# Hybrid decoder trunk: half-width attention levels, and mean, variance and activation of the convolution branch at other places among gate B's projections

## The chip, the cores and the metric

One Trainium2 chip, of which the kernel uses one core. The metric is the time of one execution in microseconds (us), lower is better. TensorE (PE) multiplies, VectorE (DVE) and ScalarE (ACT) do the elementwise work, GpSimd (POOL) a few side jobs, and SyncE (SP) issues the transfers of the weights.

## The reference

Two layers over 256 prompt tokens and 8 sample tokens, d = 1024, all in float32. What matters here is the mixer half of a layer:

```python
z = h @ w_in[l]
zq, zf, zi, zg, za, zb, gate_a, gate_b = split(z)
# branch A: gated linear recurrence, 8 heads of 128, exact per token
S_t = diag(f_t) S_{t-1} + k_t v_t^T ;  o_t = S_t^T q_t
y_a = (rms(o) * g * silu(zg)) @ w_hg_out[l]
# branch B
u = za * sigmoid(zb)
v = causal_depthwise_conv(u, width 31)
v = silu(layernorm(v, over channels) * ln_g + ln_b)
y_b = v @ w_conv_out[l]
x = x + g1 * ((sigmoid(gate_a) * y_a + sigmoid(gate_b) * y_b) @ w_o[l])
h2 = rmsnorm(x) * (1 + sc2) + sh2
x = x + g2 * (swiglu(h2) on layer 0, top-2-of-8 experts on layer 1)
```

## The kernel before

Everything is kept feature-major: a tensor of 1024 x 264 (256 prompt tokens and 8 sample tokens) is 8 tiles of 128 partitions x 264 columns. A projection of one tile is 8 float32 matmuls of 128x128 weights on 264 columns, which the trace shows as 16 instructions. Weights stream from memory in slots of 1 MB (two projections each) through a ring of 6; SP refills a buffer of the ring once TensorE has started on a later slot. Results go to seven PSUM banks in rotation, in the fixed order that `psum_order()` writes out; TensorE waits before a use until the bank's last use has been read.

Each engine runs its own program in written order, and they meet by semaphores. In the mixer TensorE walks the list REST of 32 projections: zb and za in turns (r = 0 to 15), then g (16 to 23) and gate A (24 to 31). Between two of them it does stages of the recurrence (STAGES).

The attention inside a chunk of 128 tokens is built in eight levels. Level 0 is the diagonal. Level n = 1 to 7 splits the chunk into blocks of 2m tokens, m = 64, 32, ..., 1, and takes the pairs with the key in a block's first half and the query in its second. Per level DVE makes exponents for both halves (L1573, L1574), ACT takes the exponential (L1012), DVE multiplies by keys and queries into X0 or X1 (L1586, L1587), TensorE multiplies X by itself for 16 pairs of head and chunk (16 matmuls of 128x128, four banks), and DVE copies what the level's mask keeps into `attb` (L1625, COPY_PREDICATED, one for each bank). Level n stands behind za's tile n. Behind the last one come the decayed keys: exponent L1633, product L1640, then the transposes `kt` on TensorE (L637), which wait for that product.

The convolution is 31 taps for each of 8 tiles on DVE (L1606 for the first tap, L1609 for the others), dealt out between the other work by CONV_STEPS: 8 taps behind r = 7 to 14, 5 and 3 behind 15 and 16, and so on. What is left is done behind the `ya` projections, the last 22 taps behind the eighth. Then `done(s_cv)` lets TensorE take the mean over channels (`mu`, a sum by a matmul with ones, as long as a projection).

The tail of the mixer, on TensorE: ya 0 to 7, gate B's tiles gb 0 and 1, `mu`, gb 2 and 3, `var`, gb 4 to 7, yb 0 to 7, wo 0 to 7, then the sum of squares of the next norm (`n2`). On DVE: subtract the mean (L1727), multiply by the root (L1729), multiply each yb by its gate (L1734), add (L1737); then for each wo tile the residual (L1475 to L1482). On ACT: the sigmoid of each gb (L1182), the copy of the mean (L1185), the squares (L1189), Ln and Exp for the root (L952, L958), and the activation SiLU of branch B for 8 tiles (L1196), all behind gb 7, with one signal at their end; yb 0 waits for it.

In layer 0 three weight slots of the feed-forward part are split into a rounded high half (ACT, `split_high`, L989) and the rest (DVE, `split_low`, L1444) among the wo tiles. ACT squares x behind each residual (L963).

Of the kernel before, what the change touches and what calls it, by code (L numbers as in the profile page):

```python
# [21 lines left out]
P = 128  # L22
D = 1024
KT = D // P
TP = 256
TS = 8
T = TP + TS
# [33 lines left out]
CONV_STEPS = [0] * 8 + [8] * 7 + [5, 3, 4, 8] + [9] * 3 + [6] * 8 + [3, 8]  # L61
STAGE_BANKS = {"att": 4, "vt": 4, "kt": 4, "s0": 2, "o": 4, "s1": 2, "kvs": 1, "kv": 4, "os": 1, "ot": 1, "hn": 1, "hs": 1}
MU_AFTER, VAR_AFTER = 1, 3
MROWS = 32
# [55 lines left out]
def psum_order():  # L120

    out = []
    for l in range(LAYERS):
        out.append(("n1", l))
        out += [(g, l, t) for g in ("f", "q", "i") for t in range(KT)]
        for r, (g, t) in enumerate(REST):
            out.append((g, l, t))
            for stage in STAGES.get(r, ()):
                out += [(stage[0], l) + stage[1:] + (b,) for b in range(STAGE_BANKS[stage[0]])]
        out += [("ya", l, t) for t in range(KT)]  # L130
# [57 lines left out]
def trunk_kernel(nc, x_in, c_in, par_in, stream_in, moe_in, sh_in, sc_in,  # L188
# [6 lines left out]
    with ctx:  # L195
# [246 lines left out]
        def squares_of(norm):  # L442
# [61 lines left out]
        def _(pe):  # L504
# [3 lines left out]
            def mm(out, lhsT, rhs, start=True, stop=True):  # L508
                return nc.tensor.matmul(out, lhsT, rhs, start=start, stop=stop)  # L509
# [44 lines left out]

            def project(name, src, tiles_ready=None):

                ps = open_use(name)
                for k in range(KT):
                    if tiles_ready is not None:
                        pe.wait_ge(s_h, tiles_ready + k)  # L560
                    ins = weight_mm(ps[:, 0:T], src[:, k, :], k == 0, k == KT - 1)
                ins.then_inc(psum_full, 1)
# [77 lines left out]
            def levels(l, n):  # L640
                if n == 0:
                    pe.wait_ge(s_fg, l + 1)
                    pe.wait_ge(s_qv, l + 1)
                else:
                    pe.wait_ge(s_xl, 7 * l + n)
                for b in range(4):
                    ps = open_use(("att", l, n, b))
                    for s in range(4):
                        hd, c = divmod(4 * b + s, NCH)
# [98 lines left out]
            for l in range(LAYERS):  # L748
# [187 lines left out]
        def _(act):  # L936
# [194 lines left out]
            for l in range(LAYERS):  # L1131
# [47 lines left out]
                for t in range(KT):  # L1179
# [10 lines left out]
                    if t == VAR_AFTER:  # L1190
                        inverse_root(("var", l), row[:, 1, :], s_rstd)
                own_read(("gb", l, KT - 1))
                act.sem_inc(s_sgr, 1)
                act.wait_ge(s_lnn, l + 1)
                for t in range(KT):
                    ins = act.activation(SBZ[:, t, :], SBZ[:, t, :], ACT.Silu, bias=par_of("lnb", l)[:, t:t + 1],  # L1196
                                         scale=par_of("lng", l)[:, t:t + 1])
                ins.then_inc(s_yb, 1)
                act.wait_ge(s_mix, l + 1)
# [197 lines left out]
        def _(dve):  # L1397
# [136 lines left out]
            for l in range(LAYERS):  # L1534
# [41 lines left out]
                def level_operands(n):  # L1576
# [5 lines left out]
                    if n >= 3:  # L1582

                        dve.wait_ge(psum_full, USE[("att", l, n - 2, 3)] + 1)
                    dve.wait_ge(s_exp, 8 * l + n)
# [30 lines left out]
                def levels(n, l=l):  # L1616

                    if 1 <= n < 7:
                        level_exponents(n + 1)
                    for b in range(4):  # L1620
                        name = ("att", l, n, b)
                        ps = await_use(dve, name)
                        if n > 0:
                            own_read(("att", l, n - 1, b))
                        ins = dve.copy_predicated(attb[:, 4 * b:4 * b + 4, :], bc(masks[:, n, :], 1, [P, 4, P]),  # L1625
                                                  ps[:, :].rearrange("p (a n) -> p a n", a=4))
                        freed(ins, name)
# [386 lines left out]
```

## Time and profile before

| | us |
|---|---|
| median of 3 runs | 1983.47 |
| lowest and highest | 1983.42, 1986.92 |
| profiled execution, its own time | 1983.56 |
| span of that execution in the trace | 1981.8 |
| granted TensorE clock, mean (1 is 2.4 GHz) | 0.972 |
| busy: PE, DVE, ACT, POOL | 1859.7, 1386.5, 977.8, 49.7 |

All times of rows are us from the span's start. The time of an execution is 1.8 us more than its span. Layer 0's mixer runs to about 470 us, layer 1's from about 698 to 1110, the experts take the rest. A MATMUL row's own length includes the time in the pipeline, so the pace is read from start to start.

### The profile page before, as it was taken

How to read it: one execution, taken by the hardware profiler on the slowest of the kernel's cores; microseconds unless marked ns; L12 is line 12 of the kernel's file. 1: busy time of each engine (PE TensorE's matmuls, PEld its weight loads, DVE VectorE, ACT ScalarE, POOL GpSimd, SP SyncE). 2: the span in 40 equal slices, each digit the busy share in tenths (PEclk: the TensorE clock that was granted, in tenths of full speed). 3: DMA queues.
4: the chain of work that ended last, by engine and by line, in shares of the span. 5: the costliest groups of instructions: out<-in, count | busy, mean ns of one | idle time of the engine just before them, and what ended most of it. 6: DMA issues, size and time to landing. Idle time of an engine off the chain costs nothing.

```text
span 1981.8 us, 28014 instructions
## 1 busy us (share of the span) xinstructions
PE 1859.7 (94%) x10607; PEld 1573.6 (79%) x10607; DVE 1386.5 (70%) x1994; ACT 977.8 (49%) x999; POOL 49.7 (3%) x67
## 2 busy tenths in 40 slices
PE   5999999798999999999979699999999999999996
PEld 2888777587889999877858588888888788888885
DVE  3448979324646464898922479898989798989896
ACT  3433442303424363344230277676767676767674
POOL 2000110000000000011000000000000000000000
PEclk8999999898999999999989799999999999999998
DMA  8755464233876444556422369798989798989892
GB/s 347 266 199 175 171 243 169 84 136 125 299 266 220 167 157 163 175 183 248 150 70 100 127 260 381 308 375 312 369 316 358 296 366 319 356 328 369 318 363 107
DMA packets 66774, 482.71 MB, mean 244 GB/s; under 512 B 7553, under 2 KB 7553, under 8 KB 8769
## 3 DMA queue, kind: packets, MB, share of 16 engines
q1 hardware_dynamic: 63360, 458.76, 62.0%
q10 hardware_dynamic: 2592, 17.83, 2.3%
q0 software_dynamic: 672, 4.18, 0.6%
q8 instruction: 89, 1.46, 0.3%
q14 instruction: 61, 0.49, 0.1%
HBM read 468.00 MB, written 12.73 MB: 243 GB/s over the span
## 4 chain that ended last, share of the span: by engine, by line
PE 78%; DVE 17%; ACT 2%; issue 2%; DMA 1%; SPq 0%; DVEq 0%; ACTq 0%
PE bank L509 77%; DVE big L1609 9%; DMA ring<-in_stream 1%; PE bank L884 1%; DVE big L1667 1%; DVE attb L1625 1%; DVE ring_lo L1444 1%; DVE attb L1667 0%; DVE qkv L1667 0%; ACT big_r L989 0%; ACT big L1196 0%; DVE tmp L1587 0%; DVE qkv L1678 0%; DVE tmp L1586 0%; PE bank L637 0%
## 5 line engine op out<-in xcount | busy, mean ns | idle before, releaser
L1434 DVE TENSOR_TENSOR w_lo<-ring,w_hi 128x2048 fp32r<-128x2048 f32 x266 | 597.3, 2288 | 72.1 <-ACT w_hi L977 69.4
L977 ACT ACTIVATE w_hi<-ring 128x2048 fp32r<-128x2048 f32 x266 | 498.3, 1917 | 38.4 <-PE bank L509 38.3
L509 PE MATMUL bank<-h,ring 128*128 128x264 f32 x1280 | 295.1, 387 | 0.2
L509 PE MATMUL bank<-w_hi,tok_hi 128*128 128x512 f32 x704 | 281.4, 400 | 3.8 <-issue 2.9
L509 PEld LDWEIGHTS bank<-h,ring 128*128 128x128 f32 x1280 | 239.8, 190 | 50.8 <-issue 7.4
L509 PE MATMUL bank<-w_lo,tok_hi 128*128 128x512 f32 x704 | 276.2, 392 | 0.0
L509 PE MATMUL bank<-w_hi,tok_lo 128*128 128x512 f32 x704 | 275.7, 392 | 0.0
L509 PE MATMUL bank<-big_r 128*128 128x264 f32 x736 | 215.5, 293 | 22.0 <-DVE ring_lo L1444 8.4
L509 PE MATMUL bank<-big_r,ring_lo 128*128 128x264 f32 x736 | 211.3, 287 | 0.0
L1609 DVE SCALAR_TENSOR_TENSOR big<-ubuf,par,big 128x256 f32<-128x256 f32 x480 | 209.2, 510 | 1.7 <-DVE scratch L1408 1.4
L1444 DVE TENSOR_TENSOR ring_lo<-ring,big_r 128x2048 fp32r<-128x2048 f32 x57 | 130.4, 2291 | 95.5 <-ACT big_r L989 95.1
L509 PEld LDWEIGHTS bank<-big_r 128*128 128x128 f32 x736 | 141.7, 193 | 43.5 <-issue 39.9
L989 ACT ACTIVATE big_r<-ring 128x2048 fp32r<-128x2048 f32 x57 | 109.0, 1913 | 111.0 <-DMA ring<-in_stream 108.5
L509 PE MATMUL bank<-tmp_r,big_r 128*128 128x264 f32 x560 | 160.7, 287 | 0.0
L509 PEld LDWEIGHTS bank<-w_hi,tok_hi 128*128 128x128 f32 x704 | 132.8, 189 | 29.9 <-issue 4.1
L509 PEld LDWEIGHTS bank<-w_lo,tok_hi 128*128 128x128 f32 x704 | 132.4, 188 | 28.4
L509 PEld LDWEIGHTS bank<-w_hi,tok_lo 128*128 128x128 f32 x704 | 132.8, 189 | 26.0
L509 PEld LDWEIGHTS bank<-big_r,ring_lo 128*128 128x128 f32 x736 | 141.1, 192 | 0.0
L509 PE MATMUL bank<-w_hi,hid_hi 128*128 128x512 f32 x352 | 138.4, 393 | 0.0
L509 PE MATMUL bank<-w_lo,hid_hi 128*128 128x512 f32 x352 | 137.3, 390 | 0.0
L509 PE MATMUL bank<-w_hi,hid_lo 128*128 128x512 f32 x352 | 137.2, 390 | 0.0
L509 PE MATMUL bank<-big,ring 128*128 128x264 f32 x512 | 120.6, 400 | 15.6 <-ACT big L1196 11.9
(286 smaller groups left out, 2446.3 us busy)
## 6 DMA issues: line engine op xcount, KB each, us to landing
ring<-in_moe SPq DMA_DIRECT2D x266, 1024.0 KB, 6.4
ring<-in_stream SPq DMA_DIRECT2D x169, 1024.0 KB, 4.9
big<-in_state_h ACTq DMA_DIRECT2D x4, 1024.0 KB, 4.9
out_hs<-big ACTq DMA_DIRECT2D x4, 1024.0 KB, 4.8
attb<-in_state_h ACTq DMA_DIRECT2D x2, 1024.0 KB, 4.8
qkv<-in_state_h ACTq DMA_DIRECT2D x2, 1024.0 KB, 8.2
out_hs<-attb ACTq DMA_DIRECT2D x2, 1024.0 KB, 5.9
out_hs<-qkv ACTq DMA_DIRECT2D x2, 1024.0 KB, 4.4
```

The costliest lines, as they stand in the source:

```text
L509: return nc.tensor.matmul(out, lhsT, rhs, start=start, stop=stop)
L884: ins = nc.tensor.transpose(ps[:, t * P:(t + 1) * P], HTOK[:, c % 2, t * P:(t + 1) * P], ident[:, :])
L977: act.activation(w_hi[:, n % SPLIT_RING, :], ring[:, at % RING, :], ACT.Copy).then_inc(m_hi, 1)
L989: act.activation(buf, ring[:, n % RING, :], ACT.Copy).then_inc(s_high, 1)
L1434: dve.tensor_tensor(w_lo[:, n % SPLIT_RING, :], ring[:, at % RING, :], w_hi[:, n % SPLIT_RING, :].bitcast(fp32), ALU.subtract).then_inc(m_ ...
L1444: dve.tensor_tensor(ring_lo[:, n % RING, :], ring[:, n % RING, :], high_halves(n)[0].bitcast(fp32), ALU.subtract).then_inc(s_split, 1)
L1609: ins = dve.scalar_tensor_tensor(acc, win, cw[:, t, j:j + 1], acc, ALU.mult, ALU.add)
L1625: ins = dve.copy_predicated(attb[:, 4 * b:4 * b + 4, :], bc(masks[:, n, :], 1, [P, 4, P]), ps[:, :].rearrange("p (a n) -> p a n", a=4))
L1667: ins = dve.scalar_tensor_tensor(st[:, cols], st[:, cols], fs[:, 4 * group + j, b:b + 1], ps[:, b4 * P:(b4 + 1) * P], ALU.mult, ALU.add)
```

## The change

Four edits.

- Levels 1 to 7 multiply the whole X (keys and queries) by its second halves alone: 64 moving columns in place of 128. Eight pairs of head and chunk then fit a bank, so a level takes two banks, and DVE copies each with one COPY_PREDICATED into the second halves of `attb`. The moving operand, the mask and the output are now read or written in pieces of m columns with gaps of m.
- The mean moves behind gb 2, the variance behind gb 5.
- The normalised tensor is multiplied by the root in four pairs of tiles, each with a signal. ACT takes the SiLU behind gb 6, each tile with a signal of its own, and yb 0 waits for them tile by tile.
- In layer 0 the three splits among the wo tiles stand two tiles earlier on ACT (before the squares 3, 4, 5) and one tile earlier on DVE (before the residuals 4, 5, 6).

```diff
+ATT_BANKS = [4] + 7 * [2]
-MU_AFTER, VAR_AFTER = 1, 3
+MU_AFTER, VAR_AFTER, SILU_AFTER = 2, 5, 6
...
+        def second_half(buf, n):
+            m = SPANS[n - 1]
+            return buf.rearrange("p (n a m) -> p n a m", a=2, m=m)[:, :, 1, :]
...
-                for b in range(4):
+                width = P if n == 0 else P // 2
+                for b in range(ATT_BANKS[n]):
                     ps = open_use(("att", l, n, b))
...
-                        a, w = (K, Q) if n == 0 else (as_kt(Xb[n % 2]), as_kt(Xb[n % 2]))
-                        ins = mm(ps[:, s * P:(s + 1) * P], a[:, hd, tok], w[:, hd, tok])
+                            both = as_kt(Xb[n % 2])[:, hd, tok]
+                            pair = both, second_half(both, n)
+                        ins = mm(ps[:, s * width:(s + 1) * width], *pair)
...
                 for t in range(KT):
-                    if t == 0:
-                        pe.wait_ge(s_yb, l + 1)
-                    project(("yb", l, t), SBZ)
+                    project(("yb", l, t), SBZ, (s_yb, KT * l + 1) if t == 0 else None)
...
+                    if t == SILU_AFTER:
+                        for u in range(KT):
+                            act.wait_ge(s_lnn, 4 * l + u // 2 + 1)
+                            act.activation(SBZ[:, u, :], SBZ[:, u, :], ACT.Silu, ...).then_inc(s_yb, 1)
                 own_read(("gb", l, KT - 1))
                 act.sem_inc(s_sgr, 1)
-                act.wait_ge(s_lnn, l + 1)
-                for t in range(KT):
-                    ins = act.activation(SBZ[:, t, :], SBZ[:, t, :], ACT.Silu, ...)
-                ins.then_inc(s_yb, 1)
...
-                    if l == 0 and t >= 5:
-                        split_high(FFN_BASE + t - 4)
+                    if l == 0 and 3 <= t < 6:
+                        split_high(FFN_BASE + t - 2)
...
+                            out = attb[:, 8 * b:8 * b + 8, :].rearrange("p h (n a m) -> p h n a m", a=2, m=m)[:, :, :, 1, :]
+                            ins = dve.copy_predicated(out, bc(second_half(masks[:, n, :], n), 1, [P, 8, nb, m]),
+                                                      ps[:, :].rearrange("p (h n m) -> p h n m", h=8, m=m))
...
-                dve.tensor_tensor(SBZ, SBZ, bc(row[:, 1, :], 1, [P, KT, T]), ALU.mult).then_inc(s_lnn, 1)
+                for u in range(0, KT, 2):
+                    dve.tensor_tensor(SBZ[:, u:u + 2, :], SBZ[:, u:u + 2, :], bc(row[:, 1, :], 1, [P, 2, T]), ALU.mult)\
+                        .then_inc(s_lnn, 1)
...
-                    if l == 0 and t >= 5:
-                        split_low(FFN_BASE + t - 4)
+                    if l == 0 and 4 <= t < 7:
+                        split_low(FFN_BASE + t - 3)
```

On DVE in layer 0, at level 4 (m = 8), the program before reads (exponents, copies out of the banks, operands of the next level, 16 taps):

```order
L1573 TENSOR_TENSOR tmp<-big 128x8x32x4
L1574 TENSOR_TENSOR tmp<-big 128x8x32x4
L1625 COPY_PREDICATED attb<-masks,bank 128x512 x4
L1586 TENSOR_TENSOR tmp<-tmp,qkv 128x8x32x4
L1587 TENSOR_TENSOR tmp<-tmp,qkv 128x8x32x4
L1609 SCALAR_TENSOR_TENSOR big<-ubuf,par,big 128x256 x16
```

and the program after:

```order
L1583 TENSOR_TENSOR tmp<-big 128x8x32x4
L1584 TENSOR_TENSOR tmp<-big 128x8x32x4
L1642 COPY_PREDICATED attb<-masks,bank 128x64x8 x2
L1596 TENSOR_TENSOR tmp<-tmp,qkv 128x8x32x4
L1597 TENSOR_TENSOR tmp<-tmp,qkv 128x8x32x4
L1619 SCALAR_TENSOR_TENSOR big<-ubuf,par,big 128x256 x16
```

The four copies of a level became two of the same number of elements, in pieces of 8; nothing else in the level moved.

On ACT in layer 0, from the sigmoids behind the mean's squares to the squares of the wo tiles (`tmp<-x`), where `big<-bank` is the sigmoid of a gb tile, `row<-` the Ln and Exp of the variance's root and `big<-big,par` the SiLU, before:

```order
L1182 ACTIVATE big<-bank 128x264 x2
L952 ACT_TABLE_LOAD
L952 ACTIVATE row<-bank,eps_col 128x264
L958 ACT_TABLE_LOAD
L958 ACTIVATE row<-row 128x264
L1182 ACT_TABLE_LOAD
L1182 ACTIVATE big<-bank 128x264 x4
L1196 ACT_TABLE_LOAD
L1196 ACTIVATE big<-big,par 128x264 x8
L963 ACTIVATE tmp<-x 128x264 x5
```

and after:

```order
L1192 ACTIVATE big<-bank 128x264 x3
L962 ACT_TABLE_LOAD
L962 ACTIVATE row<-bank,eps_col 128x264
L968 ACT_TABLE_LOAD
L968 ACTIVATE row<-row 128x264
L1192 ACT_TABLE_LOAD
L1192 ACTIVATE big<-bank 128x264
L1205 ACT_TABLE_LOAD
L1205 ACTIVATE big<-big,par 128x264 x8
L1192 ACT_TABLE_LOAD
L1192 ACTIVATE big<-bank 128x264
L973 ACTIVATE tmp<-x 128x264 x3
```

The variance's Ln and Exp stand behind gb 5's sigmoid instead of gb 3's, the eight SiLUs stand ahead of the last sigmoid, which has a table load of its own, and the squares of the wo tiles come in a run of three instead of five before the first split.

On TensorE in layer 0's tail, from the ya tiles (`bank<-qkv,ring`) to the yb and wo tiles (`bank<-big,ring`), with the mean (`big,ones`) and the variance (`tmp,ones`); one projection is x8 here. Before:

```order
L509 MATMUL bank<-qkv,ring 128x264 x64
L509 MATMUL bank<-h,ring 128x264 x16
L509 MATMUL bank<-big,ones 128x264 x8
L509 MATMUL bank<-h,ring 128x264 x16
L509 MATMUL bank<-tmp,ones 128x264 x8
L509 MATMUL bank<-h,ring 128x264 x32
L509 MATMUL bank<-big,ring 128x264 x128
```

and after:

```order
L516 MATMUL bank<-qkv,ring 128x264 x64
L516 MATMUL bank<-h,ring 128x264 x24
L516 MATMUL bank<-big,ones 128x264 x8
L516 MATMUL bank<-h,ring 128x264 x24
L516 MATMUL bank<-tmp,ones 128x264 x8
L516 MATMUL bank<-h,ring 128x264 x16
L516 MATMUL bank<-big,ring 128x264 x128
```

One projection of gate B moved ahead of the mean, and two stand behind the variance instead of four.

## Rows read from the trace of the kernel before

**Rows 1.** Chain that ended last: start us, us, engine, tile, line

```profile
43.91 140.37 PE bank L509 x994
...
240.61 19.63 PE bank L509 x128
```

**Rows 2.** DVE, layer 0: start us, us, engine, line, operation, operands, count [idle before]

```profile
179.54 0.42 DVE L1694 TENSOR_TENSOR ubuf<-bank,big 128x256 f32<-128x256 f32 x1 [1.15 <-PE bank L509]
...
196.33 2.56 DVE L1625 COPY_PREDICATED attb<-masks,bank 128x512 f32<-128x512 uint8 x4
198.78 1.21 DVE L1586 TENSOR_TENSOR tmp<-tmp,qkv 128x1024 f32<-128x1024 f32 x1
...
260.26 1.90 DVE L1651 SCALAR_TENSOR_TENSOR s0b<-s0b,ebl,bank 128x128 f32<-128x128 f32 x7 [10.31 <-PE bank L509]
```

**Rows 3.** TensorE in order of time, layer 0, the same columns

```profile
180.43 3.84 PE L509 MATMUL bank<-tmp 128*128 128x128 f32 x32
184.10 7.29 PE L509 MATMUL bank<-h,ring 128*128 128x264 f32 x32
...
237.00 3.62 PE L637 MATMUL bank<-ident,tmp 128*128 128x128 f32 x16 [3.49 <-DVE tmp L1640]
...
258.27 0.98 PE L509 MATMUL bank<-pick,row 128*128 128x36 f32 x8
259.08 2.03 PE L509 MATMUL bank<-tmp 128*128 128x128 f32 x16
```

**Rows 4.** TensorE in order of time, layer 1

```profile
880.47 1.97 PE L637 MATMUL bank<-ident,tmp 128*128 128x128 f32 x16 [3.45 <-DVE tmp L1640]
...
1036.86 31.54 PE L509 MATMUL bank<-big,ring 128*128 128x264 f32 x128 [5.97 <-ACT big L1196]
```

**Rows 5.** TensorE's waits in layer 1: us in total, times, longest

```profile
PE bank L509 <- DVEq L1409: 8.2, 1, 8.2
PE bank L509 <- ACT big L1196: 6.0, 1, 6.0
```

**Rows 6.** A stretch: us, busy us of each engine (instructions), PEclk, DMA share, GB/s

```profile
260.30:357.50 97.20, 87.83 (x534) 67.98 (x532) 95.46 (x260) 33.89 (x51) 7.13 (x7) 0.98 0.50 179
```

**Rows 7.** TensorE in order of time, layer 0's tail

```profile
357.57 6.64 PE L509 MATMUL bank<-big,ones 128*128 128x264 f32 x16 [8.17 <-DVEq L1409]
364.05 7.28 PE L509 MATMUL bank<-h,ring 128*128 128x264 f32 x32
...
395.10 31.57 PE L509 MATMUL bank<-big,ring 128*128 128x264 f32 x128 [5.97 <-ACT big L1196]
428.49 28.75 PE L509 MATMUL bank<-big,ring 128*128 128x264 f32 x128 [1.82 <-DVE big L1737]
```

**Rows 8.** ACT in order of time, layer 0's tail

```profile
376.72 0.42 ACT L958 ACTIVATE row<-row 128x264 f32<-128x264 f32 x1
...
389.66 1.28 ACT L1196 ACT_TABLE_LOAD   x1
390.95 4.09 ACT L1196 ACTIVATE big<-big,par 128x264 f32<-128x264 f32 x8
```

**Rows 9.** DVE in order of time, next norm of layer 0

```profile
467.19 0.71 DVE L1496 TENSOR_TENSOR h<-h,row 128x528 f32<-128x528 f32 x1 [3.61 <-ACT row L958]
```

**Rows 10.** The chain that ended last, layer 0's wo tiles and next norm

```profile
446.59 0.48 DVE x L1475
...
447.81 1.81 ACT big_r L989
449.64 2.29 DVE ring_lo L1444
...
464.87 0.48 ACT row L952
```

**Rows 11.** SyncE's queue among the wo tiles

```profile
443.47 0.33 SPq L466 DMA_DIRECT2D ring<-in_stream  x1
```

**Rows 12.** The page's DMA issues: KB each, median us from issue to landing

```profile
ring<-in_stream SPq DMA_DIRECT2D x169, 1024.0 KB, 4.9
```

More of the change, by code:

```diff
@@ L128, in psum_order @@
             for stage in STAGES.get(r, ()):
-                out += [(stage[0], l) + stage[1:] + (b,) for b in range(STAGE_BANKS[stage[0]])]
+                count = ATT_BANKS[stage[1]] if stage[0] == "att" else STAGE_BANKS[stage[0]]
+                out += [(stage[0], l) + stage[1:] + (b,) for b in range(count)]
         out += [("ya", l, t) for t in range(KT)]
@@ L553, in split_project, with project @@
                 ins.then_inc(psum_full, 1)
-            def project(name, src, tiles_ready=None):
+            def project(name, src, ready=None):
                 ps = open_use(name)
                 for k in range(KT):
-                    if tiles_ready is not None:
-                        pe.wait_ge(s_h, tiles_ready + k)
+                    if ready is not None:
+                        pe.wait_ge(ready[0], ready[1] + k)
                     ins = weight_mm(ps[:, 0:T], src[:, k, :], k == 0, k == KT - 1)
@@ L645, in levels @@
                     pe.wait_ge(s_xl, 7 * l + n)
-                for b in range(4):
+                width = P if n == 0 else P // 2
+                for b in range(ATT_BANKS[n]):
                     ps = open_use(("att", l, n, b))
-                    for s in range(4):
-                        hd, c = divmod(4 * b + s, NCH)
+                    for s in range(HC // ATT_BANKS[n]):
+                        hd, c = divmod(HC // ATT_BANKS[n] * b + s, NCH)
                         tok = slice(c * CH, (c + 1) * CH)
-                        a, w = (K, Q) if n == 0 else (as_kt(Xb[n % 2]), as_kt(Xb[n % 2]))
-                        ins = mm(ps[:, s * P:(s + 1) * P], a[:, hd, tok], w[:, hd, tok])
+                        if n == 0:
+                            pair = K[:, hd, tok], Q[:, hd, tok]
+                        else:
+                            both = as_kt(Xb[n % 2])[:, hd, tok]
+                            pair = both, second_half(both, n)
+                        ins = mm(ps[:, s * width:(s + 1) * width], *pair)
                     ins.then_inc(psum_full, 1)
@@ L1191, in _ @@
                         inverse_root(("var", l), row[:, 1, :], s_rstd)
+                    if t == SILU_AFTER:
+                        for u in range(KT):
+                            act.wait_ge(s_lnn, 4 * l + u // 2 + 1)
+                            act.activation(SBZ[:, u, :], SBZ[:, u, :], ACT.Silu, bias=par_of("lnb", l)[:, u:u + 1],
+                                           scale=par_of("lng", l)[:, u:u + 1]).then_inc(s_yb, 1)
                 own_read(("gb", l, KT - 1))
                 act.sem_inc(s_sgr, 1)
[L1194 to L1198 removed]
                 act.wait_ge(s_mix, l + 1)
@@ L1582, in level_operands @@
                     if n >= 3:
[L1584 removed]
+                        dve.wait_ge(psum_full, USE[("att", l, n - 2, ATT_BANKS[n - 2] - 1)] + 1)
                     dve.wait_ge(s_exp, 8 * l + n)
@@ L1619, in levels @@
                         level_exponents(n + 1)
-                    for b in range(4):
+                    if n > 0:
+                        own_read(("att", l, n - 1, ATT_BANKS[n - 1] - 1))
+                    for b in range(ATT_BANKS[n]):
                         name = ("att", l, n, b)
                         ps = await_use(dve, name)
[L1623 to L1626, printed above, removed]
+                        if n == 0:
+                            ins = dve.copy_predicated(attb[:, 4 * b:4 * b + 4, :], bc(masks[:, n, :], 1, [P, 4, P]),
+                                                      ps[:, :].rearrange("p (a n) -> p a n", a=4))
+                        else:
+                            m = SPANS[n - 1]
+                            nb = P // (2 * m)
+                            out = attb[:, 8 * b:8 * b + 8, :].rearrange("p h (n a m) -> p h n a m", a=2, m=m)[:, :, :, 1, :]
+                            ins = dve.copy_predicated(out, bc(second_half(masks[:, n, :], n), 1, [P, 8, nb, m]),
+                                                      ps[:, :].rearrange("p (h n m) -> p h n m", h=8, m=m))
                         freed(ins, name)
```

2 lines of the change are left out of this document (1 added, 1 removed).

## The prediction

> **What bounds the kernel now.** I read the chain that ended last first, because it says which engine's delay is the kernel's delay. It is TensorE from 43.9 us for 140 us [rows 1], then DVE, then TensorE for 19.6 us [rows 1], then DVE to the end of the convolution, then TensorE's tail with two holes. So the two halves of the change have to be read in different stretches.
>
> In the attention levels DVE waits for TensorE as late as 179.54 us (1.15 us, the za tile of level 4) [rows 2]; from there DVE has no idle time to speak of, and at 237.00 TensorE waits 3.49 us for DVE's decayed keys, 3.45 us in layer 1 [rows 3, 4]. That is the only place in this stretch where TensorE is held. Behind it TensorE runs through 19.6 us without a hole, while DVE waits 10.31 us for its result [rows 2]. So what the levels save is worth what it moves the `kt` transposes, not what it takes off DVE's busy time. From 260.3 to 357.5 us DVE is busy for 95.46 of 97.2 us [rows 6] and everything there just moves with its start.
>
> The tail has two waits of TensorE: 8.17 us for the convolution before the mean, 5.97 us for the SiLU before yb [rows 7], and layer 1 shows 8.2 and 6.0 [rows 5]. Both are followed by slow work. The mean, a sum as long as a projection, takes 6.48 us from start to start (357.57 to 364.05); yb takes 31.57 us where wo, the same eight projections, takes 28.75 [rows 7]. A projection is 28.75/8, less 0.17 us of pipeline at the end: 3.57 us.
>
> **The tail, worked out.** S is the start of the mean on TensorE, set by DVE's last tap, which the change does not touch. Before, yb starts at S + 37.53 (395.10 - 357.57). After: gb 2 is done inside the old wait, which shrinks from 8.17 to 4.60 us. Then come the mean, gb 3 to 5, the variance, gb 6 and 7: six times 3.57, 21.4 us, behind the mean's end E.
>
> Does the SiLU come in time? The variance ends at E + 14.3. Its Exp ends at 377.14 in the trace [rows 8], which is 2.4 us behind the variance's end there (364.05 + 3 x 3.57 = 374.76), so the root is ready at E + 16.7. A pair of tiles on DVE has 528 columns; the multiplication of that shape takes 0.71 us [rows 9], so the first pair is there at E + 17.4 and the others in step. ACT meanwhile loads the sigmoid's table (1.28 us) to E + 18.0, does gb 6's sigmoid (0.4, the projection ends at E + 17.9), loads SiLU's table to E + 19.7, and needs 4.09/8 = 0.51 us for each tile [rows 8]: the first is ready at E + 20.2, the eighth at E + 23.8. TensorE ends gb 7 at E + 21.4 and wants tile k at E + 21.4 + 0.45 k. The margin is 1.2 us at the first tile and 0.7 us at the last. So no wait. Behind the eight SiLUs are queued a further table load (1.28) and gb 7's sigmoid (0.4), to E + 25.5; DVE needs it for yb 0, whose projection ends at E + 25.0. That is half a microsecond late, and nobody waits, since the bank is wanted seven uses later.
>
> How long is the mean now? A wait of 3.49 us in layer 0 left the transposes at 3.62 us where layer 1, after 3.45 us, had them at 1.97 [rows 3, 4]; waits of 6 and 8.2 us were followed by slow work in both layers. So a wait of 4.6 us lies where it can go either way: 3.57 us at 2.4 GHz, 6.48 us if the clock falls to 1.2 GHz as now. I take 5.0. Then yb starts at S + 26.4, 11.1 us earlier (9.6 to 12.5). With no hole before it yb runs at the pace of wo: 31.57 - 28.75 = 2.8 us. Together 13.9 us for each layer, 27.8 for both (24.9 to 30.7).
>
> **The levels, worked out.** On DVE a level's four copies take 2.45 us from 196.33 to 198.78 [rows 2], 0.61 each for 512 elements. Two remain, of as many elements, in pieces down to one. If a piece costs nothing, 1.22 us go; no row shows this copy in pieces, so the lower bound is that the pieces eat it all, 0. I take 1.22, since the next operands (level 6, m = 2) are written in pieces of 2 and take 1.21 us for 1024 elements [rows 2], 1.18 ns each, as the copies' 1.20 ns in one piece. On TensorE a level's 32 instructions take 3.67 us (180.43 to 184.10), 115 ns each at 128 columns; at 36 columns the pace is (259.08 - 258.27)/8 = 101 ns [rows 3]. So 64 columns cost between 3.24 and 3.67 us a level, a gain of 0 to 0.43; I take 0.35, as 64 is nearer to 36. Seven levels: 2.45 us (0 to 3.0).
>
> The Trainium skill (TensorE: Matmul & The Clock Gate, LDWEIGHTS) has loading the weights cost the number of their columns over 1.2 GHz, whatever the moving side is. That is 107 ns for these 128 columns, an estimate of 3.41 us a level: 0.26 saved instead of 0.35, and a total 1.3 us smaller. The row of 101 ns lies a little below that floor, so I keep to the row.
>
> Now both sides at `kt`. TensorE can be there 3.49 + 2.45 = 5.9 us earlier. DVE: what it saves before level 4's za tile is lost, as it waits there for TensorE, which comes 3 x 0.35 = 1.05 us earlier; then levels 4 to 7 save 4 x 1.22 = 4.9, together 5.9 us. The two meet, so I take 5.9 us in layer 0, and 5.9 in layer 1 (3.45 + 2.45). In layer 0 the hole that made the transposes slow goes too: 3.62 - 1.97 = 1.65 us more. GpSimd's work behind the last za tile and ACT's exponential move along with them. Sum: 7.6 + 5.9 = 13.5 us.
>
> **The splits, worked out.** W is wo's start (428.49). Before, each of the last three tiles costs a ring of ACT's high half (1.81), DVE's low half (2.29), residual and square, and the next norm's Ln starts at 464.87, W + 36.4 [rows 10]. After: wo t's result is there at W + 3.8 + 3.57 t (tile 4 at 446.59 [rows 10]). ACT's first high half runs from W + 12.2, the second from W + 15.7, each ahead of DVE's low half at W + 15.4 and W + 19.2. The third needs a slot that SP issues at 443.47 [rows 11], W + 15.0, landing 4.9 us later [rows 12]; its high half ends at W + 21.8, and DVE wants it at W + 22.7. DVE's three low halves end at W + 17.7, 21.5 and 25.0, each ahead of or level with the next result (18.1, 21.7, 25.2), so the residuals keep TensorE's pace. Its sum of squares then ends at W + 28.6 + 3.57 = 32.1, and Ln starts at W + 32.3: 4.1 us earlier (3 to 4.1). It is on the path, in layer 0 alone.
>
> **Sum.** 27.8 + 13.5 + 4.1 = 45.4 us. The profiled execution took 1983.56 (span 1981.8), 0.1 us from the median of 1983.47, so 1938.2 us.
>
> **The rivals.**
>
> *Narrow multiplications at the old pace.* If weights alone set TensorE's pace, it reaches `kt` only 3.49 and 3.45 us earlier, and DVE's further gain is idle time. Loss 2 x 2.45 = 4.9: 1943.1. For it: the 115 ns at 128 columns is close to the 101 at 36. Against: it isn't the same.
>
> *The copies in pieces cost as much as now.* Then DVE brings the keys only 1.05 us earlier, in both layers, and layer 0's hole stays with its slow transposes: attention gains 2.1 instead of 13.5: 1949.6. For it: pieces of 1 and 2 elements in output and mask. Against: the operands of level 6 in pieces of 2.
>
> *The SiLU late.* The margin is 0.7 us. If the pairs, tables and tiles on ACT keep TensorE as long as now and yb slow, each layer gives back 5.97 + 2.82: 1955.8. For it: ACT changes its table five times from Ln to the last sigmoid. Against: every term has a row.
>
> *Slower than before: strided columns.* The moving operand now skips m of every 2m columns. No row shows TensorE reading so. TensorE is on the path through all 14 levels, so each microsecond on a level costs 14. From the sum, 45.4/14 = 3.2 us more on a level decides the sign: 6.6 us, 205 ns an instruction against 115. At 8 us a level the time is 1938.2 + 14 x 4.7 = 2004. Against: it needs each column to cost nearly four times as much as a column does now. The Trainium skill (Advanced Engine Details and Errata, SBUF Cachelines) asks for two hits on each 16 bytes for full speed; with m = 1 every second float32 is read, which are two, so by that rule there is no penalty. No run here shows it yet.
>
> **How the numbers follow.** The likeliest case, all terms as summed, has 0.68: 1938.2, own range 1934 to 1943. Old pace on TensorE 0.12, costly copies 0.08, late SiLU 0.07, strided columns 0.02, a gain larger than summed 0.03. The range takes the clock's two levels (2.9 us either way in all) and goes to the second rival's time: 1932 to 1951. A measurement of this kernel tells 0.2%, 4 us, from no change. All cases but the strided columns are faster by more; parts of it short of the sign, and something unseen that eats the rest, are 0.02 for the same: 0.96 faster, 0.02 same, 0.02 slower.
>
> **What would show it.** In the changed profile: level copies of 0.6 us, two per level; 32 instructions of a level in 3.2 to 3.4 us; no wait of TensorE ahead of `kt` beyond 0.5 us; a wait of 4.6 us before the mean; none before yb, and yb in 28.8 us; n2's Ln at W + 32.3 in layer 0. Wrong if TensorE waits for ACT at yb 0, if level copies grow with smaller pieces, or if the mean's wait is longer, which would say that DVE's part in front of it did not move along.

## The result, and the profile after

| | before | after |
|---|---|---|
| median, us (runs) | 1983.68 (4) | 1956.49 (4) |
| lowest to highest | 1983.42 to 1986.92 | 1950.79 to 1956.66 |
| profiled execution (span) | 1983.56 (1981.8) | 1950.79 (1949.1) |

The ratio is 0.9852, 95% interval 0.9832 to 0.9873: faster by 27.2 us, where 45.4 were predicted. The median lies above the forecast of 1938.2 and above its range, 1932 to 1951; the sign is right. The profiled execution is the fastest of the four, so its trace holds 32.7 us of gain. The rest lies in how executions differ.

The tail first. Here is TensorE in layer 0 after the change, in order of time, the columns as in [rows 7]:

```profile
357.87 5.42 PE L516 MATMUL bank<-big,ones 128*128 128x264 f32 x16 [4.62 <-DVEq L1419]
363.13 10.84 PE L516 MATMUL bank<-h,ring 128*128 128x264 f32 x48
373.81 3.72 PE L516 MATMUL bank<-tmp,ones 128*128 128x264 f32 x16
377.37 7.28 PE L516 MATMUL bank<-h,ring 128*128 128x264 f32 x32
384.49 28.64 PE L516 MATMUL bank<-big,ring 128*128 128x264 f32 x128
414.95 28.75 PE L516 MATMUL bank<-big,ring 128*128 128x264 f32 x128 [1.82 <-DVE big L1756]
```

The wait before the mean is 4.62 us (predicted 4.60), the mean takes 5.26 from start to start (taken as 5.0), yb starts 26.62 behind S (26.4), has no wait, and lasts 28.64 (28.8). ACT shows why the SiLU is in time, against [rows 8]:

```profile
379.36 0.42 ACT L968 ACTIVATE row<-row 128x264 f32<-128x264 f32 x1
379.80 1.28 ACT L1192 ACT_TABLE_LOAD   x1
...
381.54 1.28 ACT L1205 ACT_TABLE_LOAD   x1
382.83 4.09 ACT L1205 ACTIVATE big<-big,par 128x264 f32<-128x264 f32 x8
```

The first SiLU is done near 383.35, 1.1 us ahead of yb 0 at 384.49; the margin was worked out as 1.2. From the mean's start to wo's start it takes 57.08 us, where it took 70.92 (357.57 to 428.49 in [rows 7]): 13.84 us of gain in layer 0, and by the same stages 13.93 in layer 1. The chain at the end of wo, against [rows 10], shows Ln 32.35 us behind wo's start (predicted 32.3):

```profile
439.92 7.36 PE bank L516 x33
...
447.30 0.48 ACT row L962
```

Now the levels, on DVE, from the za tile of level 4 to the decayed keys. [rows 2] are the same place before:

```profile
180.34 0.42 DVE L1711 TENSOR_TENSOR ubuf<-bank,big 128x256 f32<-128x256 f32 x1 [1.21 <-PE bank L516]
...
185.05 0.71 DVE L1642 COPY_PREDICATED attb<-masks,bank 128x512 f32<-128x512 uint8 x1 [1.00 <-PE bank L516]
185.66 1.22 DVE L1596 TENSOR_TENSOR tmp<-tmp,qkv 128x1024 f32<-128x1024 f32 x1
...
197.06 1.32 DVE L1642 COPY_PREDICATED attb<-masks,bank 128x512 f32<-128x512 uint8 x2
199.19 1.23 DVE L1596 TENSOR_TENSOR tmp<-tmp,qkv 128x1024 f32<-128x1024 f32 x1 [0.82 <-ACT tmp L1022]
...
210.61 2.46 DVE L1642 COPY_PREDICATED attb<-masks,bank 128x512 f32<-128x512 uint8 x2
...
222.35 2.45 DVE L1642 COPY_PREDICATED attb<-masks,bank 128x512 f32<-128x512 uint8 x2 [0.22 <-DVE scratch L1418]
224.60 2.75 DVE L1650 TENSOR_TENSOR tmp<-big 128x2048 f32<-128x2048 f32 x1
...
227.54 7.46 DVE L1619 SCALAR_TENSOR_TENSOR big<-ubuf,par,big 128x256 f32<-128x256 f32 x8 [0.17 <-DVE scratch L1418]
234.92 2.28 DVE L1657 TENSOR_TENSOR tmp<-tmp,qkv 128x2048 f32<-128x2048 f32 x1
```

Two copies take 1.2 us at level 5 (m = 4), but 2.25 at levels 6 and 7 (m = 2 and 1), 1.12 each. At level 5 DVE then waits 0.82 for ACT's exponential, at level 4 it waits 1.00 for the second bank. And TensorE, whose `kt` still waits 2.95 and 2.92 us in the two layers, against [rows 3, 4]:

```profile
145.57 3.79 PE L516 MATMUL bank<-tmp 128*128 128x64 f32 x32
149.19 1.11 PE L516 MATMUL bank<-h,ring 128*128 128x264 f32 x4
...
181.23 3.79 PE L516 MATMUL bank<-tmp 128*128 128x64 f32 x32
184.85 0.89 PE L516 MATMUL bank<-h,ring 128*128 128x264 f32 x3
...
237.26 2.77 PE L644 MATMUL bank<-ident,tmp 128*128 128x128 f32 x16 [2.95 <-DVE tmp L1657]
...
860.52 1.97 PE L644 MATMUL bank<-ident,tmp 128*128 128x128 f32 x16 [2.92 <-DVE tmp L1657]
```

A level takes 3.62 us, as at m = 64 so at m = 8, where 128 columns took 3.67. The kernel before started its first level here:

```profile
144.77 3.84 PE L509 MATMUL bank<-tmp 128*128 128x128 f32 x32
```

From the first level's start to the fourth's are 35.66 us in both kernels (144.77 to 180.43 in [rows 3], 145.57 to 181.23), so that not even the 0.05 us of a level came through. Everything in this trace is 0.80 us later from the first level on, so measured from there `kt` came 0.54 us earlier in layer 0 and 0.53 in layer 1, and not 5.9.

### The profile page after: what moved, and what is told of

Same layout as the page of the kernel before. It is cut to its first block, busy times and chain, and to the rows that moved or that the text cites. A ratio compares the mean times of both kernels' runs of the same rounds, so it can differ in the third digit from the quotient of the medians.

```text
span 1949.1 us, 27952 instructions
## 1 busy us (share of the span) xinstructions
PE 1850.2 (95%) x10607; PEld 1568.4 (80%) x10607; DVE 1375.3 (71%) x1972; ACT 980.5 (50%) x1001; POOL 49.7 (3%) x67
## 4 chain that ended last, share of the span: by engine, by line
PE 80%; DVE 17%; issue 1%; DMA 1%; ACT 1%; SPq 0%; DVEq 0%; ACTq 0%
PE bank L516 79%; DVE big L1619 9%; PE bank L894 1%; DMA ring<-in_stream 1%; DVE big L1684 1%; DVE attb L1642 0%; DVE attb L1684 0%; DVE qkv L1684 0%; DVE tmp L1597 0%; DVE qkv L1695 0%; DVE big L1739 0%; DVE tmp L1596 0%; DVE tmp L1650 0%; DVE qkv L1692 0%; PE bank L644 0%
## 5 line engine op out<-in xcount | busy, mean ns | idle before, releaser
L516 PE MATMUL bank<-big,ring 128*128 128x264 f32 x512 | 114.8, 386 | 3.6 <-DVE big L1756 3.6
```

## The experiments

All times are set against the kernel before in the same comparison (medians 1982.6 to 1983.9). "Gain at kt" is how much the time from the first level (m = 64) to layer 0's `kt` shrank in the trace.

| kernel | median, us (runs) | ratio, 95% interval | gain at kt, us |
|---|---|---|---|
| after_again | 1956.77 (4) | 0.9861 [0.9844, 0.9877] | 0.54 |
| after_third | 1954.85 (4) | 0.9861 [0.9846, 0.9877] | 0.54 |
| tail_only | 1961.37 (4) | 0.9884 [0.9867, 0.9900] | 0.00 |
| levels_only | 1978.74 (7) | 0.9975 [0.9964, 0.9987] | 0.55 |
| splits_only | 1980.65 (10) | 0.9983 [0.9973, 0.9993] | 0.02 |
| dense_mask | 1948.65 (1) | one execution, no interval | 0.54 |
| dense_out | 1952.34 (1) | one execution, no interval | 0.69 |
| half_weights | 1947.6 (1) | one execution, no interval | 5.12 |
| dense_cover | 1952.85 (4) | 0.9843 [0.9819, 0.9868] | 1.54 |
| cover_only | 1953.59 (5) | 0.9847 [0.9834, 0.9861] | 1.53 |
| add_pieces | 3581.38 (4), other values (see below) | | 2.57 |
| gp_later | 1945.85 (5) | 0.9817 [0.9804, 0.9830] | 3.66 |
| gp_later_before | 1973.68 (4) | 0.9948 [0.9933, 0.9964] | 3.66 |
| gp_later_cover | 1944.82 (4) | 0.9810 [0.9795, 0.9825] | 3.65 |

### The parts alone, and the whole again

tail_only is the kernel before with the moved mean, variance and SiLU, and with the pairs of tiles:

```diff
-MU_AFTER, VAR_AFTER = 1, 3
+MU_AFTER, VAR_AFTER, SILU_AFTER = 2, 5, 6
```

> The kernel before with the tail's edit alone (mean behind gate B's third tile, variance behind the sixth, pairs, SiLU ahead of the last tile). My first working: 13.9 us a layer, 27.8 in all, so about 1956. The trace of the changed kernel already shows 13.8 and 13.9 from the mean to wo. Theory A (the tail and the splits carry the whole gain): 1955 to 1957. Rival B (tail and levels share the gain, because DVE's earlier end matters too): 1960 or more. If the slower runs of the changed kernel (three of four at 1956.5 against the profiled 1950.8) come from the tail, this kernel shows two times some 6 us apart as well.

levels_only is the kernel before with the narrow levels (`ATT_BANKS`, `second_half`), splits_only with the two conditions of the splits:

```diff
-                    if l == 0 and t >= 5:
-                        split_high(FFN_BASE + t - 4)
+                    if l == 0 and 3 <= t < 6:
+                        split_high(FFN_BASE + t - 2)
...
```

> The kernel before with the narrow levels alone. My first working gave 13.5 us. Theory A, from the changed kernel's trace: the copies of levels 6 and 7 take 1.12 us each (pieces of 2 and 1 elements) against 0.61 in larger pieces, level 5's saving is eaten by a wait for ACT's exponential, TensorE's level stays at 3.62 us; 0.5 us for a layer, plus 0.8 from a shorter slow stretch: 1 to 2 us in all, 1982. Rival: the levels give more where the tail does not follow: below 1978.

> The kernel before with the three earlier splits of layer 0 alone. First working 4.1 us: 1979.4. The changed kernel's trace shows 4.0 to the start of the feed-forward part and a further 2.0 behind it, where a 2.1 us wait of TensorE at 495 us is gone. Theory A: that wait is tied to the splits (one more slot split early), so this kernel shows 6 us, 1977.5. Rival: the wait goes or stays by the moment at which slots land, and this kernel keeps it: 1979.5.

after_again is the changed kernel as it is.

> The changed kernel again, for its two times. Three of four runs took 1956.5 and the profiled one 1950.8. If the profile of this run is one of the long ones, its trace has one place where some 6 us more pass; theory A: a wait of TensorE for a landed or split weight slot in the feed-forward part or at the start of the experts. Rival: clock levels spread over many places, with no single place above 2 us.

The gains are 22.6, 5.2 and 3.3 us, 31.1 together, where the whole gives 27.2. The intervals, 2 to 3 us either way for each part, do not tell the sum from the whole. In the traces the tail and the splits do nearly what was worked out: tail_only saves 13.75 us from the mean's start to wo's in layer 0 and 12.55 in layer 1, and splits_only saves 4.04 from wo's start to the feed-forward part. The levels fall short in levels_only as they do in the whole.

The medians did not land where they were expected. tail_only, at 1961.37, lies where its rival had it, 1960 or more, but the rival's reason (tail and levels share the gain) isn't in the trace, where `kt` gained nothing. Most of what is missing against 27.8 us is lost outside the edit: 1.1 and 1.6 us between `kt` and the mean of the two layers, at a granted clock of 0.57 (236 to 244 us) and 0.77 (866.5 to 874) where the kernel before had 0.79 and 1.00 at the same stages, and 1.6 us behind layer 1's wo. levels_only gained 5.2 us (2.6 to 7.1) in the median where 1 to 2 were expected, and its profiled execution, at 1982.11, gained 1.5; what the faster ones did better is open. splits_only gained 3.3 us (1.4 to 5.4): the interval holds the 4 us of its rival and not the 6 of its theory.

The executions of one kernel differ by 2 to 8 us. The profiled one of after_again took 1958.25, that of after 1950.79. Set side by side, the two traces part in steps of 0.4 to 1.7 us at seven places: layer 0's `kt` (1.3), two in the feed-forward part (0.9 and 1.2), layer 1's `kt` (1.7), its mean (1.6), the norm behind its wo (0.8) and the experts (0.4). Two of them, TensorE's rows for layer 1 of after_again:

```profile
863.34 3.32 PE L644 MATMUL bank<-ident,tmp 128*128 128x128 f32 x16 [2.92 <-DVE tmp L1657]
866.46 4.08 PE L516 MATMUL bank<-h,ring 128*128 128x264 f32 x16
...
983.92 6.84 PE L516 MATMUL bank<-big,ones 128*128 128x264 f32 x16 [4.61 <-DVEq L1419]
990.60 9.73 PE L516 MATMUL bank<-h,ring 128*128 128x264 f32 x43
```

The waits are those of after, 2.92 and 4.62. But the same transposes take 3.12 us from start to start where they took 1.81, and the mean 6.68 where it took 5.08. The granted clock goes with it. These are windows of 7 us around layer 1's `kt`, in after and then in after_again (columns as in [rows 6]):

```profile
859.50:866.50 7.00, 5.98 (x38) 5.46 (x39) 7.00 (x15) 2.71 (x7) 0.00 (x0) 1.00 0.16 64
```

```profile
862.00:869.00 7.00, 5.66 (x26) 5.29 (x27) 7.00 (x14) 2.94 (x6) 0.00 (x0) 0.76 0.21 85
```

1.00 is 2.4 GHz all through; 0.76 holds a stretch at 1.2 GHz. So after one and the same wait of about 3 us the clock falls in one execution and not in the next. The other steps go with a lower granted clock too, but for the 0.9 us in the feed-forward part: there the clock is 1.00 in both, and TensorE waits 0.70 us for ACT that it did not wait in after. Over the 16 executions of the kernel before that ran beside these, the five slowest (1984.9 to 1986.6) have a mean clock of 0.968 to 0.971, the four fastest (1981.6 to 1983.0) 0.971 to 0.973.

### What a level costs

dense_mask copies the masks' second halves once into one dense tensor and leaves the output in pieces; dense_out keeps the mask in pieces and writes the output to the first 64 columns of each block, so its attention is another:

```diff
-   out = attb[:, 8 * b:8 * b + 8, :].rearrange("p h (n a m) -> p h n a m", a=2, m=m)[:, :, :, 1, :]
+   out = attb[:, 8 * b:8 * b + 8, 0:P // 2].rearrange("p h (n m) -> p h n m", m=m)
```

> The changed kernel with each level's mask laid out once in one stretch of 64 bytes; the copy's output stays in pieces of m. It asks why a level copy of 512 elements takes 0.61 us in pieces of 4 or more and 1.12 us in pieces of 2 and 1. Theory A, the one-byte mask read in pieces costs it: every copy now takes 0.61 us. Rival B, the output written in pieces costs it: 1.12 us stays at levels 6 and 7. If A, level 6's gain is mostly eaten by a wait of 0.8 us for ACT's exponential as at level 5, and TensorE's wait for the decayed keys falls from 2.95 us by some 1.2.

> The changed kernel with the copy's output in one stretch of 64 columns and the mask left in pieces; the attention values land in the wrong columns. Theory A (mask): levels 6 and 7 stay at 1.12 us a copy. Rival B (output): all at 0.61 us.

Levels 6 and 7 on DVE in dense_mask:

```profile
207.32 2.46 DVE L1647 COPY_PREDICATED attb<-dense,bank 128x512 f32<-128x512 uint8 x2
219.07 2.46 DVE L1647 COPY_PREDICATED attb<-dense,bank 128x512 f32<-128x512 uint8 x2 [0.22 <-DVE scratch L1423]
```

and in dense_out:

```profile
210.41 1.35 DVE L1642 COPY_PREDICATED attb<-masks,bank 128x512 f32<-128x512 uint8 x2
212.54 1.23 DVE L1596 TENSOR_TENSOR tmp<-tmp,qkv 128x1024 f32<-128x1024 f32 x1 [0.78 <-ACT tmp L1022]
...
222.00 1.35 DVE L1642 COPY_PREDICATED attb<-masks,bank 128x512 f32<-128x512 uint8 x2 [0.22 <-DVE scratch L1418]
223.24 3.77 DVE L1650 TENSOR_TENSOR tmp<-big 128x2048 f32<-128x2048 f32 x1
```

So the output's small pieces are the price, not the mask's: 1.12 us against 0.61 to 0.63 for 512 elements. But of the copies' 2 us of gain only 0.15 reached `kt` (0.69 against 0.54): ACT's exponential ate 0.78 at level 6, and behind level 7 the next exponent took 3.77 us in place of 2.75 (2.53 in the kernel before). Something else was there.

half_weights multiplies the first 64 columns of X alone (as weights) by the second halves; the products and the copies then have 64 partitions, and the attention is another.

```diff
-                            pair = both, second_half(both, n)
+                            pair = both[:, 0:P // 2], second_half(both, n)
...
```

> The changed kernel with 64 weight columns instead of 128 at levels 1 to 7 (only the first 64 rows of each product are made and copied, so attention is incomplete). It asks what holds a level's 32 instructions at 113 ns. Theory A, loading 128 weight columns: the pace falls to 60 ns or so, a level to about 2 us. Rival B, something fixed for each instruction: 113 ns stays. By both, DVE still decides when the decayed keys are there: under A TensorE reaches that point some 11 us earlier and waits all of it, and layer 1's mixer is no shorter; if it is shorter by more than 1 us, TensorE was on the path of the levels after all.

A level on TensorE:

```profile
175.13 2.08 PE L516 MATMUL bank<-tmp 128*64 128x64 f32 x32
177.14 6.05 PE L516 MATMUL bank<-h,ring 128*128 128x264 f32 x26
```

2.01 us a level, 63 ns an instruction, where 128 weight columns give 113 ns with 64 moving columns and 115 with 128. The moving side is hidden; the weights set the pace. `kt` came 5.12 us earlier, with a wait of 6.70: up to the za tile of level 4 DVE moves with TensorE, once TensorE does get faster. The expectation had said that DVE decides and the mixer gets no shorter; its own sign for the contrary, more than 1 us, came.

dense_cover (with the dense masks) and cover_only (without) set four taps, of the sixteen that stood behind them, between the copies and the operands of levels 4 to 6, so that DVE has work while ACT takes its exponential:

```diff
+BETWEEN = [0, 0, 0, 0, 4, 4, 4, 0]
...
                     if 1 <= n < 7:
+                        for _ in range(BETWEEN[n]):
+                            next(conv, None)
                         level_operands(n + 1)
```

> The changed kernel with the mask in one stretch and, at levels 4 to 6, 4 of the 16 convolution taps behind the level put between its copies and the next level's products, where DVE waited 0.82 us for ACT. Theory A (DVE's path decides): levels 5, 6 and 7 give DVE 0.8 + 1.0 + 1.0 us, TensorE's wait for the decayed keys falls from 2.95 to about 0.2 us, 2.8 us a layer, 5.6 us in all, and the slow stretch behind the wait goes with it, 1 to 2 us more: 1949 to 1951 against 1956.5. Rival B (output in pieces is the cost): only the 0.8 us a layer, 1955. Rival C: TensorE or ACT takes over at once, no change.

> The changed kernel with four convolution taps set between the copies and the operands of levels 4 to 6, the mask in pieces as changed. If ACT's exponential (0.82 us at level 5) and level 4's second bank are the losses, the wait of level 5 is gone and the decayed keys start about 1.0 us earlier against za's first attention level than in the changed kernel, with TensorE's wait before the kt transposes at 1.9 to 2.1 us; the copies of levels 6 and 7 stay at 1.12 us each. In time 1 to 2 us per layer at most against the changed kernel in the same call. If the gain of the earlier run with dense masks was only a spread between executions, no difference.

The wait for ACT is gone, the gain at `kt` is 1.5 in both, TensorE's wait there 1.95 and 1.97. That is what cover_only was expected to show; dense_cover was expected to leave 0.2 us of wait if the mask was the cost, and it is not. cover_only's median is 1.3 us below that of the changed kernel beside it (after_third), which the intervals do not tell from nothing.

> The changed kernel once more, beside the one with the taps. If executions spread by single stretches at the lower clock, the median lies between 1951 and 1959 and the profiled execution shows a kt gain of 0.5 us against the first attention level again.

add_pieces is cover_only with the last two levels' copies replaced by an addition in the same pieces (it adds what the mask would leave out, so its values are others; its execution is 1634 us longer behind layer 1's wo, probably since each expert gets another number of tokens, so the time of the whole says nothing and layer 0 alone is read):

```diff
+                            if n >= 6:
+                                ins = dve.tensor_tensor(out, src, out, ALU.add)
...
```

> The same with the copies of levels 6 and 7 replaced by additions of the bank onto the same second halves (TENSOR_TENSOR, output and second input in pieces of 2 and 1; what the mask would leave out is added too). If the price of small pieces belongs to COPY_PREDICATED's output, an addition takes 0.6 to 0.7 us, DVE's keys start 2.0 us earlier than with the taps alone, TensorE's wait before kt falls from about 2 us to under 0.5 us, and kt comes 3 to 3.5 us earlier against the first attention level than in the kernel before. If any write in pieces of 1 and 2 is slow out of a bank, the additions take 1.1 us too and kt stays where the taps put it. If the next exponent (2.75 us) grows as it did with the contiguous output, to 3.8 us, the wait stays above 1 us.

```profile
220.16 1.30 DVE L1645 TENSOR_TENSOR attb<-bank,attb 128x512 f32<-128x512 f32 x2 [0.22 <-DVE scratch L1419]
221.37 3.80 DVE L1656 TENSOR_TENSOR tmp<-big 128x2048 f32<-128x2048 f32 x1
```

The additions take 0.60 us each from start to start in pieces of 1, and as much in pieces of 2. So the dear thing is COPY_PREDICATED writing such pieces, not pieces as such. And again the exponent behind it grew, to 3.80 us; 0.92 us of wait stayed at `kt`, which came 1.0 us earlier than in cover_only and not 2.0. The exponent grows with the time that it shares with one copy on GpSimd: 0.31 us shared in the kernel before, 0.53 shared and 0.22 more in the changed kernel, 1.57 shared and 1.27 more here. No run moved that copy, so this is read from the overlaps alone.

### What makes the keys late

The row to read was there in the kernel before. Ahead of the keys stand eight taps, 227.54 to 234.92 in the list above. One group of them by its durations (columns: shortest, median, longest, ns), in the kernel before and then after:

```profile
L1609 DVE SCALAR_TENSOR_TENSOR big<-ubuf,par,big x8: 471/472/4680, 227.3 to 234.3; 128x256 f32<-128x256 f32 x8
```

```profile
L1619 DVE SCALAR_TENSOR_TENSOR big<-ubuf,par,big x8: 473/473/4684, 227.5 to 234.5; 128x256 f32<-128x256 f32 x8
```

Seven taps take 0.47 us and one takes 4.68. GpSimd in the changed kernel at that time:

```profile
223.30 1.83 POOL L1372 COPY big<-sconv 128x1856 f32<-128x1856 f32 x1
...
228.36 3.97 POOL L1375 TENSOR_TENSOR sconv<-sconv,par 128x1920 f32<-128x1920 f32 x1
```

The long tap is the second of the eight and ends near 232.62, 0.3 us behind the multiplication, as it does in the kernel before. gp_later makes GpSimd wait until the first bank of the chunk's output stage is full, where DVE idles 10.3 us in the kernel before; gp_later_before is the same line in the kernel before, gp_later_cover the same on cover_only:

```diff
                 pool.dma_start(cs_out[l], SNEW).then_inc(s_csout, 16)
+                pool.wait_ge(psum_full, USE[("o", l, 0)] + 1)
```

> The changed kernel with one wait more on GpSimd: its multiplication of the sample tokens' window (3.97 us, beside which one convolution tap of 256 columns took over 4 us on DVE, right ahead of the decayed keys) starts only when the first bank of the chunk's output stage is full, where DVE idles 10.3 us. Theory: the keys were late by this stall and not by the copies alone. The eight taps in front of the keys take 3.2 to 3.6 us in place of 7.46, the keys wait for ACT's exponential until about 231.5 us, TensorE's wait before kt falls from 2.95 to under 0.5 us in both layers, kt comes 3.5 us earlier against the first attention level than in the kernel before, and the time falls by 6 to 8.5 us against the changed kernel, to 1948 to 1950. Rival, the tap is slow for another reason (its own columns or a transfer): the taps stay at 7.4 us and nothing moves. Second rival, the stall moves to where DVE is busy: the wait before the mean grows by 4 us in each layer and the time does not fall.

> The same wait in the kernel before, with its attention levels as they were. Theory: TensorE's 3.49 and 3.45 us before kt vanish without any change of the copies; with the faster transposes (up to 1.65 us) 7 to 8.6 us in all, to about 1975 to 1977. If the copies matter as much as the stall, some 2 us of wait remain in each layer and the gain is 3 to 4 us.

> GpSimd's wait together with the four taps between copies and operands at levels 4 to 6. With the wait before kt already gone, the order of the taps should be worth 0 to 1 us a layer: only what TensorE's za tiles gain. If the copies still set the keys, it is 1.0 us a layer faster than GpSimd's wait alone.

gp_later on DVE, GpSimd and TensorE:

```profile
227.47 3.26 DVE L1620 SCALAR_TENSOR_TENSOR big<-ubuf,par,big 128x256 f32<-128x256 f32 x8 [0.17 <-DVE scratch L1419]
231.47 2.29 DVE L1658 TENSOR_TENSOR tmp<-tmp,qkv 128x2048 f32<-128x2048 f32 x1 [0.74 <-ACT tmp L1022]
...
246.32 4.24 POOL L1376 TENSOR_TENSOR sconv<-sconv,par 128x1920 f32<-128x1920 f32 x1 [18.03 <-PE bank L516]
...
234.07 1.91 PE L644 MATMUL bank<-ident,tmp 128*128 128x128 f32 x16
```

and TensorE in gp_later_before, where DVE copies four banks a level as ever:

```profile
233.84 1.91 PE L637 MATMUL bank<-ident,tmp 128*128 128x128 f32 x16
```

The eight taps take 3.26 us in place of 7.46, while GpSimd's other work, the transfer ahead of the multiplication included, stayed where it was. The wait at `kt` is gone in both layers, in both kernels, and `kt` gains 3.66 us with or without narrow levels: with the wait gone TensorE sets the time, and the narrow levels add nothing there. The slow stretch goes with the wait, as the prediction had it: from `kt` to the mean layer 0 is 1.68 us shorter in gp_later_before. The line alone is worth 9.0 us on the kernel before (1973.68 against 1982.63), a little more than the 7 to 8.6 expected; gp_later stands at 0.9817 where the changed kernel stood at 0.9861 and 0.9852. gp_later_cover, 1944.82, is not told from gp_later, 1945.85: with the wait gone, the order of taps is worth 1 us at most. The wait before the mean is 4.63 us in gp_later, as before it, so the multiplication did not come back in DVE's busy stretch. gp_later's 1945.85 is also 2 us below what was expected of it; that part is open.

The Trainium skill (SBUF — State Buffer, SBUF: two separate sides) says that DVE and GpSimd share one pair of ports, that a DVE instruction with two inputs in SBUF meets there a GpSimd instruction that reads SBUF, and that the loser blocks until the other's whole instruction is over. The trace agrees on the length: a tap has two such inputs, and it lost 4.2 us, about the 3.97 us of one GpSimd instruction. By the rows the tap had begun 0.42 us ahead of the multiplication, in both kernels, so they do not show why it was the tap that lost. The COPY_PREDICATED at 222.35, which reads a bank, kept its 1.12 us beside GpSimd's copy of 1.83.

## Why the prediction was wrong, step by step

- **The tail, 27.8 us: right in the trace, 13.84 and 13.93.** The waits, the SiLU and yb came as worked out, the mean took 5.26 and 5.08 where 5.0 had been set between two bounds.
- **The splits, 4.1 us: right.** From wo's start to the feed-forward part's first matmul 4.03 us were saved (splits_only: 4.04). A further 1.8 us came unforeseen between there and layer 1's first level, 1.0 of it a wait for ACT that vanished. It belongs to no edit: after_again, the same kernel, loses 0.45 us in this stretch, after_third gains 0.7, and the wait is gone in levels_only too, which has no splits moved.
- **The levels, 13.5 us: this is the step that failed.** The step "the two meet, so I take 5.9 us in layer 0, and 5.9 in layer 1" gave 0.54 and 0.53, and the 1.65 for fast transposes hung on the hole being closed; it stayed, at 2.95. Both of its terms failed, DVE's 4 x 1.22 us and TensorE's 7 x 0.35. Copies in pieces were taken at 0.61 us on the ground of operands in pieces of 2; the copy with a mask is another operation and costs 1.12 below m = 4. TensorE was given 0.35 us a level by the row with 36 columns; a level saved 0.05, nothing of which reached the next level, and half_weights shows that the weights bind. Each saving on DVE was passed on whole; instead it went to ACT's exponential (0.82 at level 5), to the second bank (1.00 at level 4), and behind level 7 into GpSimd's copy. From the za tile of level 4 to the keys, levels 4 to 7 gave 0.06, 0.31, 0.17 and 0.00 us. And the prediction did not ask what the 3.49 us at `kt` were made of: a single tap of 4.68 us behind GpSimd held the keys. That tap did not eat the saving, as the eight taps take 7.46 us before and after; it made the wait that the levels were to shorten. gp_later_before shows this last point, dense_out, add_pieces, the cover kernels and half_weights the others, but for GpSimd's copy, which no run moved.
- **Two rivals came true in part.** "Narrow multiplications at the old pace", given 0.12, had its condition met: 3.62 us a level against 3.67. Its time, 1943.1, did not come, as it left DVE's saving whole. "Copies in pieces cost as much as now", given 0.08, said that the keys come 1.05 us earlier and the time is 1949.6. It is the nearest to what happened, though at the first five levels the copies did cost half, and its 1.05 us from TensorE is not there either. That the profiled execution is 1.2 us from its number is luck: the 1.8 us gained by no edit stand in it.
- **The clock, "2.9 us either way in all": too small.** It was counted at the mean alone. It falls or stays at six waits of TensorE, and the profiled executions of one kernel differ by 7.5 us. With the levels at 1.1 us in place of 13.5 the sum is 33.0, with the unforeseen 1.8 us 34.8; the trace of after, which starts its levels 0.8 us late and loses 1.1 behind layer 1's wo, holds 32.7, the median 27.2 (5.5 less). That these 5.5 us are mostly losses to the clock is read from after_again's trace alone, where 0.9 us of the difference are a wait for ACT; the executions that make the median left no trace.
- **Strided columns cost nothing**, as taken: 3.62 us a level with pieces of 64 and of 8. The rule of the Trainium skill (TensorE: Matmul & The Clock Gate, LDWEIGHTS) put a floor of 107 ns under an instruction with 128 weight columns and so came nearer than the row of 101 ns that I preferred; it measured 113, and 63 with 64 columns.

## What to carry to other kernels

When an engine waits for another, list the late engine's work by the longest single instruction, not by the mean of a group: eight taps at "1000 ns" were seven at 0.47 and one at 4.68 us, and what stood beside that one on GpSimd was the cause. A saving on an engine counts only up to its next wait, so follow it wait by wait to the place where it is to be cashed. An operation's price in small pieces is read from that operation, not from another with the same pieces.

## What the runs showed of the hardware

- COPY_PREDICATED from a bank, 512 float32 elements: 0.60 to 0.63 us with output pieces of 4 and more, 1.12 us with pieces of 2 and 1; the mask's pieces do not matter. TENSOR_TENSOR with the same output pieces: 0.60. The Trainium skill (Advanced Engine Details and Errata, SBUF Cachelines) asks for two hits on each 16 bytes; pieces of 2 give two, and the masked copy was slow all the same, so here the measurement decides.
- A DVE operation with two inputs in SBUF stood still for about the length of GpSimd's multiplication: 4.68 us for a tap of 0.47; and it took 3.8 us for an exponent of 2.5 beside GpSimd's 1.83 us copy. Right behind DVE's idle stretch two further taps take 2.21 and 2.11 us beside the next two GpSimd multiplications (3.93 together), in gp_later from 258.32 on and in the kernels before and after too; to move those was not tried.
- After one and the same wait of TensorE, 2.92 us, its clock fell in one execution of a kernel (0.76 over 7 us) and not in another (1.00); the 16 transposes behind it took 3.12 or 1.81 us.
